# A depthwise causal convolution moved from per-tap diagonal matrices to a layout of 32 channels by 4 token phases

## The chip, the cores and the metric

The kernel runs on the 8 cores of one Trainium2 chip. A core has TensorE (PE, matrix products into eight PSUM banks), VectorE (DVE), ScalarE (ACT), GpSimd (POOL) and SyncE (SP); each follows its own instruction list and waits on semaphores. In this kernel POOL issues the loads of the weights and SP all other transfers; the sixteen DMA engines of the core move both. The metric is the device time of the slowest core in microseconds, the median of several executions.

## The reference, cut to what matters

A residual block over `x` (2 sequences of 4096 tokens, 2048 channels): a half-step SwiGLU feed-forward layer, a token mixer, a second feed-forward layer and a final norm. The change lies in the mixer, and in it mainly in the convolution branch:

```python
CONV_K = 31; W_CONV = 1024; POOL_WINDOWS = (2, 4, 8, 16)
proj = n @ w_in                                  # 7168 columns
a, g = jnp.split(proj[..., :2048], 2, axis=-1)
a = a * sigmoid(g)                               # GLU, 1024 channels
a = depthwise_causal_conv(a, conv_w) + conv_b    # 31 taps, one filter per channel
a = silu(layer_norm(a, ln_a_g, ln_a_b))          # norm over the 1024 channels of a token
y_a = a @ w_a_out + b_a_out
v = proj[..., 2048:3072]                         # four groups of 256 channels
mixed = trailing_mean(v, window) - v             # windows 2, 4, 8, 16
y_b = (per-group linear map of mixed + b_b_group) * ls_b
mix = (sigmoid(gate_a) * y_a + sigmoid(gate_b) * y_b) @ w_out
```

## The kernel before, in words

Each core has 1024 tokens of one sequence and a halo of 32 tokens before them, T = 1056 in all; nothing passes between cores. Activations lie with channels on the 128 partitions and tokens along a partition. The residual `hT` is in 32 bits, the normalised `nT` in bf16, and the region `U` and, during the mixer, also `hT` are used again for other tiles: `spill` (L530) writes `hT` to DRAM ahead of the mixer and `reload` (L534) brings it back. The weights stream through a ring of ten slots (L294).

The order of the work is that in which the Python code calls `Sched.add`. Every engine executes its own operations in that order, and the scheduler only derives the waits from the byte ranges that an operation reads and writes. Hence an operation that waits holds up everything behind it on its engine. All matmuls go through the helper on L247, all ACT operations through L257, the DVE ones through L261 (two tensors), L266, L272 (scalar and two tensors), L275 (copy) and L278 (reciprocal).

The mixer has these stages. The GLU units: for each of 8 chunks of 128 channels two projections of 16 matmuls per token block (352 tokens, TB3), a sigmoid on ACT and a product on DVE into `Babf`; the first three chunks are split, two token blocks early and the third late (`split_head`). Then six pool units: a projection, copied to `Bv` by ACT, shifted additions and a mean on DVE into `Bmx`. There is one `Bv[0]`, so the copies of a pool unit wait until DVE has finished with the pool unit before. Then the convolution: for a chunk, `build_diag` makes 31 diagonal 128x128 matrices, one for each tap, and for each half of 512 tokens 31 matmuls accumulate a shifted `Babf` in one bank; ACT writes the result (`Bcv`) and its square (`Bsqm`). Then the statistics of the layer norm: products of `Bcv` (32-bit) and `Bsqm` with matrices of 1/1024, for two halves, each in a bank of its own. Then, for each half, a pool unit on PE, and on DVE and ACT the root, the reciprocal, two passes over 8 chunks and a silu into `Bz`, and the additions of that pool unit. Last the gate loop over 16 output chunks: per half 16 + 16 matmuls for two gates, 2 from `Bmx`, 8 from `Bz`; then `w_out`.

Of the kernel before, what the change touches and what calls it, by code (L numbers as in the profile page):

```python
# [10 lines left out]
P = 128  # L11
# [18 lines left out]
C_CB = 224  # L30
C_LG = 232
C_LB = 240
C_BA = 248
C_BB = 264
C_LS = 280
C_CW = 296
C_HM = 544
C_CNT = 545
C_ID = 609
NPP = 737  # L40
# [95 lines left out]
def build_nc():  # L136
# [13 lines left out]
    w2_out = nc.dram_tensor("w2_out", [KC, P, NH, P], F32, kind="ExternalInput").ap()  # L150
    hscr = nc.dram_tensor("hscr", [KC, P, TOWN], F32, kind="Internal").ap()
# [4 lines left out]
    with es:  # L156
# [26 lines left out]
        dma_sems = {"pp": sem("sem_pp"), "o": sem_o, "cb": sem("sem_cb")}  # L183
# [41 lines left out]
        Btf = uview(7392, 1, 16, F32)  # L225
        Bm = uview(0, KC, TOWN, BF16)
# [309 lines left out]

        def mixer():
            halves = [(0, 512), (512, 1024)]

            def glu_evict(c, bks, blks):  # L540
                for (ba, bg), (x, y) in zip(bks, blks):
                    w = y - x
                    ti = tctr[0] % 4
                    tctr[0] += 1
                    op_act(tmp[:, ti, 0:w], psum[bg][:, 0:w], AF.Sigmoid, [psr(bg)], [Btmp.r(ti, 0, w)])
                    op_tt(Babf.ap3[:, c, x:y], psum[ba][:, 0:w], tmp[:, ti, 0:w], ALU.mult,
                          [psr(ba), Btmp.r(ti, 0, w)], [Babf.r(c, x, y)])
                    if x == 0:
                        op_ts(Babf.ap3[:, c, 0:HALO], Babf.ap3[:, c, 0:HALO], pp[:, C_HM:C_HM + 1], None, ALU.mult, None,
                              [Babf.r(c, 0, HALO), Bpp.r(0, C_HM, C_HM + 1)], [Babf.r(c, 0, HALO)])  # L550

            def build_diag(c):
                Bd = Bdgs[c % 2]
                for k in range(31):
                    sc_ap = pp[:, C_CW + c * 31 + k:C_CW + c * 31 + k + 1]
                    rd = [("identb", 0, 1), Bpp.r(0, C_CW + c * 31 + k, C_CW + c * 31 + k + 1)]
                    if k % 3 != 0:
                        op_ts(Bd.ap3[:, k, :], identb[:], sc_ap, None, ALU.mult, None, rd, [Bd.r(k)])
                    else:
                        op_act(Bd.ap3[:, k, :], identb[:], AF.Identity, rd, [Bd.r(k)], scale=sc_ap)  # L560

            def pool_mm(c):
                sl = fill_kc(w_in[16 + c])
                vp = slot_view(sl, KC, P)
                for (x, y) in TB3:
                    w = y - x
                    bk = new_bank()
                    mm_group(bk, vp, lambda kc: nT[:, kc, x:y], lambda kc: Bn.r(kc, x, y), w, KALL, sl)
                    op_act(Bv.ap3[:, 0, x:y], psum[bk][:, 0:w], AF.Copy, [psr(bk)], [Bv.r(0, x, y)])

            def pool_dve(c):
                g = c // 2
                op_ts(Bv.ap3[:, 0, 0:HALO], Bv.ap3[:, 0, 0:HALO], pp[:, C_HM:C_HM + 1], None, ALU.mult, None,
                      [Bv.r(0, 0, HALO), Bpp.r(0, C_HM, C_HM + 1)], [Bv.r(0, 0, HALO)])
                cur = 0
                for lvl in range(g + 1):
                    sh = 1 << lvl
                    nxt = 1 if cur != 1 else 2
                    op_tt(Bv.ap3[:, nxt, 16:T], Bv.ap3[:, cur, 16:T], Bv.ap3[:, cur, 16 - sh:T - sh], ALU.add,
                          [Bv.r(cur, 16 - sh, T)], [Bv.r(nxt, 16, T)])  # L580
                    cur = nxt
                op_stt(Bmx.ap3[:, c, :], Bv.ap3[:, cur, HALO:T], 1.0 / POOL_W[g], Bv.ap3[:, 0, HALO:T], ALU.mult, ALU.subtract,
                       [Bv.r(cur, HALO, T), Bv.r(0, HALO, T)], [Bmx.r(c)])
# [373 lines left out]
```

How the kernel before makes its waits and increments, by code:

```python
        def run_engine(ename, eng):  # L838
            ops = S.ops[ename]
            for i, op in enumerate(ops):
                for (key, val) in op["waits"]:
                    if key[0] == "e":
                        eng.wait_ge(sem_e[key[1]], S.msnum[key[1]][val])
                    else:
                        eng.wait_ge(dma_sems[key[1]], val)
                ins = op["emit"](eng)
                if op["dma"] is not None:
                    ins.then_inc(dma_sems[op["dma"]], 16)
                elif op["ms"]:
                    ins.then_inc(sem_e[ename], 1)
# [18 lines left out]
            @block.sync  # L869
            def _(e):
                run_engine("sp", e)
                e.wait_ge(sem_o, n_out)
```

## Time and profile before

| | |
|---|---|
| median of 3 runs | 2764.68 us (2763.49 to 2860.2) |
| profiled execution, its time | 2762.93 us |
| span of its slowest core (core 6) | 2761.4 us |
| spans of all cores | 2760.2 to 2761.4 us |
| mean granted TensorE clock by core | 0.974 to 0.994 |
| busy share of PE, DVE, ACT, POOL | 95%, 33%, 15%, 11% |
| convolution, first to last matmul | 1251.9 to 1359.1 us |

The profile shows one execution. Busy time is counted per engine; "idle before" is the time that an engine sat waiting ahead of an instruction, with what ended it. The timeline merges neighbouring instructions of one kind: the length runs from the first start to the last end, and "x96" is their count. A 32-bit matmul is recorded as two instructions. A granted clock of 1.00 is 2.4 GHz and 0.50 is 1.2 GHz.

### The profile page before, as it was taken

How to read it: one execution, taken by the hardware profiler on the slowest of the kernel's cores; microseconds unless marked ns; L12 is line 12 of the kernel's file. 1: busy time of each engine (PE TensorE's matmuls, PEld its weight loads, DVE VectorE, ACT ScalarE, POOL GpSimd, SP SyncE). 2: the span in 40 equal slices, each digit the busy share in tenths (PEclk: the TensorE clock that was granted, in tenths of full speed). 3: DMA queues.
4: the chain of work that ended last, by engine and by line, in shares of the span. 5: the costliest groups of instructions: out<-in, count | busy, mean ns of one | idle time of the engine just before them, and what ended most of it. 6: DMA issues, size and time to landing. Idle time of an engine off the chain costs nothing.

```text
span 2761.4 us, 38066 instructions; the slowest of 8 cores (2760.2 to 2761.4 us)
## 1 busy us (share of the span) xinstructions
PE 2612.7 (95%) x14880; PEld 1425.6 (52%) x14880; DVE 921.1 (33%) x1391; ACT 419.6 (15%) x737; POOL 290.1 (11%) x543
## 2 busy tenths in 40 slices
PE   1489999999999999999979999999999999999997
PEld 1256666666666665664434444444444444444445
DVE  4234445444454337234172222450012100120026
ACT  3210000010001014214231111250000000000013
POOL 1111111111111100000000110000000000000002
PEclk9999999999999999999989999999999999999998
DMA  9999999899998956640045556355444444444435
GB/s 232 170 163 148 148 157 155 131 147 148 157 155 130 146 107 129 111 71 17 1 91 85 86 88 130 54 87 83 76 77 76 77 76 77 77 76 77 67 63 157
DMA packets 89838, 296.98 MB, mean 108 GB/s; under 512 B 9792, under 2 KB 15936, under 8 KB 89536
## 3 DMA queue, kind: packets, MB, share of 16 engines
q0 software_dynamic: 75744, 259.29, 59.5%
q1 hardware_dynamic: 13920, 35.25, 3.8%
q8 instruction: 123, 2.02, 0.3%
q14 instruction: 51, 0.42, 0.1%
HBM read 536.99 MB, written 16.78 MB: 201 GB/s over the span
## 4 chain that ended last, share of the span: by engine, by line
PE 88%; DMA 5%; DVE 3%; ACT 2%; issue 1%; POOL 0%; DVEq 0%; SPq 0%; ACTq 0%; POOLq 0%
PE ps L247 88%; DMA ring<-w_ada 4%; ACT nT L257 1%; DVE U L261 1%; DMA hT<-xT 1%; DVE hT L261 1%; DVE hT L272 0%; ACT L257 0%; DVE rs L278 0%; POOL ring L294 0%; ACT rs L257 0%; DVE tmp L278 0%; ACT tmp L257 0%; DVEq L843 0%; DVE tmp L261 0%
## 5 line engine op out<-in xcount | busy, mean ns | idle before, releaser
L247 PE MATMUL ps<-nT,ring 128*128 128x352 bf16 (+1 forms) x9216 | 1662.0, 343 | 34.0 <-DVE tmp L275 18.0
L247 PEld LDWEIGHTS ps<-nT,ring 128*128 128x128 bf16 x9216 | 903.3, 98 | 777.8 <-issue 48.7
L247 PE MATMUL ps<-U,ring 128*128 128x352 bf16 (+3 forms) x4480 | 799.0, 339 | 0.0
L247 PEld LDWEIGHTS ps<-U,ring 128*128 128x128 bf16 x4480 | 436.6, 98 | 351.4 <-issue 0.8
L257 ACT ACTIVATE tmp<-ps 128x352 f32<-128x352 f32 (+1 forms) x308 | 162.1, 530 | 1845.3 <-PE ps L247 1833.3
L261 DVE TENSOR_TENSOR U<-tmp,ps 128x352 bf16<-128x352 f32 (+1 forms) x220 | 128.8, 587 | 906.2 <-PE ps L247 894.0
L272 DVE SCALAR_TENSOR_TENSOR hT<-ps,ghT,hT 128x352 f32<-128x352 f32 (+3 forms) x288 | 183.0, 636 | 361.4 <-PE ps L247 361.4
L361 DVE SCALAR_TENSOR_TENSOR ring<-ring,rs 128x2048 bf16<-128x2048 bf16 x112 | 253.0, 2284 | 1.4 <-DMA ring<-w_adaD 1.4
L294 POOL DMA_DIRECT2D ring<-w_in x232 | 123.3, 534 | 1019.9 <-PE ps L247 989.4
L294 POOL DMA_DIRECT2D ring<-w_out x118 | 62.7, 531 | 587.2 <-PE ps L247 561.9
L294 POOL DMA_DIRECT2D ring<-w_adaD x112 | 59.6, 532 | 544.5 <-PE ps L247 489.3
L272 DVE SCALAR_TENSOR_TENSOR tmp<-ps,pp_sb,tmp 128x512 f32<-128x512 f32 x64 | 47.8, 750 | 194.4 <-ACT tmp L257 176.2
L257 ACT ACTIVATE nT<-hT 128x512 bf16<-128x512 f32 (+4 forms) x138 | 79.3, 583 | 199.8 <-DVE hT L272 190.6
L247 PE MATMUL ps<-U,hT 128*128 128x512 bf16 x496 | 107.4, 379 | 0.0
L261 DVE TENSOR_TENSOR U<-U,nT 128x352 f32<-128x352 f32 (+2 forms) x90 | 63.3, 703 | 73.0 <-ACT nT L257 71.2
L257 ACT ACTIVATE nT<-U,adaT,gsT 128x512 bf16<-128x512 f32 (+3 forms) x80 | 70.3, 905 | 103.8 <-DVE U L261 103.3
L247 PEld LDWEIGHTS ps<-U,hT 128*128 128x128 bf16 x496 | 48.1, 97 | 59.0
L247 PE MATMUL ps<-scb,ring 128*128 128x1 bf16 x512 | 17.8, 165 | 53.6 <-DMA ring<-w_ada 47.6
L261 DVE TENSOR_TENSOR U<-hT,rs 128x512 f32<-128x512 f32 (+3 forms) x80 | 63.7, 809 | 8.6 <-ACT nT L257 7.6
L247 PEld LDWEIGHTS ps<-scb,ring 128*128 128x128 bf16 x512 | 16.3, 104 | 63.7 <-issue 63.7
L266 DVE TENSOR_SCALAR hT<-identb,pp_sb 128x128 bf16<-128x128 bf16 x160 | 33.3, 252 | 44.1 <-PE ps L247 43.7
L247 PE MATMUL ps<-U,ones32D 128*128 128x352 f32 (+1 forms) x16 | 8.3, 647 | 41.3 <-DVE U L261 41.3
(53 smaller groups left out, 407.9 us busy)
## 6 DMA issues: line engine op xcount, KB each, us to landing
ring<-w_in POOLq DMA_DIRECT2D x232, 512.0 KB, 7.3
ring<-w_adaD POOLq DMA_DIRECT2D x112, 512.0 KB, 7.9
ring<-w_out POOLq DMA_DIRECT2D x80, 512.0 KB, 6.8
ring<-w_ada POOLq DMA_DIRECT2D x32, 512.0 KB, 23.8
ring<-w_out POOLq DMA_DIRECT2D x38, 384.0 KB, 5.9
hT<-xT SPq DMA_DIRECT2D x4, 2112.0 KB, 21.2
hscr<-hT SPq DMA_DIRECT2D x16, 512.0 KB, 9.4
hT<-hscr SPq DMA_DIRECT2D x16, 512.0 KB, 8.9
```

Source lines behind the costliest of these rows:

```text
L247: e.matmul(o, l, r, start=st, stop=sp, skip_group_check=sk),
L257: return e.activation(o, i, f, **kw)
L261: S.add(eng, lambda e, o=out_ap, a=in0, b=in1, p=op: e.tensor_tensor(o, a, b, p), reads=reads, writes=writes)
L266: return e.tensor_scalar(o, a, x, None, p0)
L272: e.scalar_tensor_tensor(o, a, s, b, p0, p1), reads=reads, writes=writes)
L294: S.add("pool", lambda e, o=dst, i=src: e.dma_start(out=o, in_=i, max_dma_last_dim=8192), reads=first_rd, writes=[(("ring", s), eoff * 2, ...
L361: e.scalar_tensor_tensor(o, a, 1.0, b, ALU.mult, ALU.mult, accum_out=acc),
```

## The change

A phase is a residue of the token number modulo 4. The host now stores the tokens of a core ordered by phase, halo and own tokens each for themselves, and undoes this in the output; nothing else in the kernel depends on the order of tokens. `glu_evict` writes a chunk of `Babf` so that each phase with its 8 halo tokens is one run of 264; for that a block of 352 tokens is cut at the borders of the phases. When a chunk is complete, `to_phase` issues 16 transfers on SP's queue, each of 32 partitions by 264 elements: a block of `Bx4` has 32 channels by 4 phases on its partitions. With this, 31 taps on 4 phases are 9 shifts of one token group, each with a full 128x128 matrix (`Bw`, made on DVE by `build_w`, four products of 1152 elements per chunk, from weights that one transfer brings). A chunk of 128 channels has four blocks of 9 matmuls with 256 columns each, 36 in place of 62 with 512 columns.

The sums for the norm are no longer made by matmuls over all chunks: DVE adds the results and their squares of each pair of blocks into `acc_s` and `acc_q`, and `ln_stats` folds them and sums over partitions with one 32-bit matmul, placed in the middle of pool unit 7. `ln_apply` normalises a chunk in two DVE operations of 1024 elements and four silus into `Bz4`, and `from_phase` brings it back with 16 transfers of 32 partitions by 256 elements on SP into `Bz`. The units alternate in a written order (P pool, C convolution, G GLU). The gates of the first two output chunks move ahead of the loop, with their sigmoids kept in `Bsig` and `tmp`. The pool units work on four blocks (288, 256, 256, 256 tokens, TB4), and a shift by one or two tokens is two additions there, over phases.

On PE, the piece from the last GLU unit to the first product with `Bz` is this before (`ones` and `ones_ln` are the matrices of 1/1024; a matmul from `hT` with `ring` reads `Bmx`, one from `U` with `ring` reads `Bz`):

```order
L247 MATMUL ps<-nT,ring 128x352 x928
L247 MATMUL ps<-U,hT 128x512 x496
L247 MATMUL ps<-hT,ones 128x512 x8
L247 MATMUL ps<-U,ones_ln 128x512 x8
L247 MATMUL ps<-hT,ones 128x512 x8
L247 MATMUL ps<-U,ones_ln 128x512 x8
L247 MATMUL ps<-nT,ring 128x352 x96
L247 MATMUL ps<-nT,ring 128x512 x32
L247 MATMUL ps<-hT,ring 128x512 x2
L247 MATMUL ps<-U,ring 128x512 x8
```

And now, from the end of pool unit 6 over the last convolution unit (36 matmuls), with pool unit 7 around the statistics:

```order
L260 MATMUL ps<-nT,ring 128x256 x48
L260 MATMUL ps<-hT,U 128x256 x36
L260 MATMUL ps<-nT,ring 128x288 x16
L260 MATMUL ps<-nT,ring 128x256 x16
L260 MATMUL ps<-rs,oblk 128x512
L260 MATMUL ps<-nT,ring 128x256 x32
L260 MATMUL ps<-nT,ring 128x512 x128
L260 MATMUL ps<-hT,ring 128x512 x2
L260 MATMUL ps<-U,ring 128x512 x8
```

Between the statistics and the first product with `Bz` there are now 162 other matmuls.

On SP's queue, the rows from the last transfers of `to_phase` into those of `from_phase` (L576 and L583; a row with a wait is the first transfer of a chunk); before, nothing stood between the spills and the reloads:

```order
L576 DMA hT<-U 32x264 [waits sem_act,sem_dve]
L576 DMA hT<-U 32x264 x15
L583 DMA U<-hT 32x256 [waits sem_dve,sem_xi0,sem_act,sem_pe]
L583 DMA U<-hT 32x256 x15
L583 DMA U<-hT 32x256 [waits sem_dve,sem_pe,sem_act,sem_xi1]
L583 DMA U<-hT 32x256 x15
L583 DMA U<-hT 32x256 [waits sem_act,sem_xi2]
L583 DMA U<-hT 32x256 x15
```

There are 128 transfers of each kind, and only the first of each sixteen has waits of its own.

On DVE, the last additions of pool unit 6, the sums of convolution unit 7, the statistics and the passes of `ln_apply` now stand in this order:

```order
L274 TENSOR_TENSOR U<-U 128x4x256
L285 SCALAR_TENSOR_TENSOR hT<-U 128x1024
L274 TENSOR_TENSOR U<-U,pp_sb 128x16
L274 TENSOR_TENSOR hT<-U 128x4x4
L274 TENSOR_TENSOR rs<-rs,hT 128x512
L274 TENSOR_TENSOR rs<-rs,U 128x512
L274 TENSOR_TENSOR rs<-rs 128x256 x2
L288 COPY rs<-ps 128x256
L274 TENSOR_TENSOR rs<-rs 128x256
L274 TENSOR_TENSOR rs<-ps,rs 128x256
L291 RECIPROCAL rs<-rs 128x256
L274 TENSOR_TENSOR hT<-hT,rs 128x1024 x16
```

The two rows of sums on 512 elements stand twice there (once for each pair of blocks) and are shown once. The sums are behind the pool additions, and everything of the norm is behind the sums.

The diff, cut:

```diff
+NPH = 4
+OWN = TOWN // NPH
+PHW = T // NPH
+HPH = HALO // NPH
+CHB = P // NPH
+NBLK = WC // CHB
+NM = 9
...
-        Bsqm = Bz
-        Bcv = hview(0, 8, TOWN, F32)
-        Bmx = hview(8192, 8, TOWN, BF16)
-        Bdgs = (hview(12288, 31, P, BF16), hview(14272, 31, P, BF16))
+        Bw = uview(8448, 5, NM * P, BF16)
+        Bsq = uview(8448 + 2880, 2, 2 * OWN, F32)
+        Bsig = [uview(1024 * (i + 1), 1, TOWN, F32) for i in range(3)]
+        Bx4 = hview(0, NBLK, PHW, BF16)
+        Bz4 = hview(0, NBLK, OWN, BF16)
+        By = hview(4224, NBLK, OWN, F32)
+        Bmx = hview(12416, 8, TOWN, BF16)
...
+            def to_phase(c):
+                for j in range(NPH):
+                    for p in range(NPH):
+                        S.add("sp", lambda e, o=Bx4.ap3[p * CHB:(p + 1) * CHB, NPH * c + j, :],
+                              i=Babf.ap3[j * CHB:(j + 1) * CHB, c, p * PHW:(p + 1) * PHW]: e.dma_start(out=o, in_=i),
+                              reads=[Babf.r(c)], writes=[Bx4.rr(NPH * c, NPH * c + NPH)], dma=("xi", c))
+
+            def from_phase(c):
+                for j in range(NPH):
+                    for q in range(NPH):
+                        S.add("sp", lambda e, o=Bz.ap3[j * CHB:(j + 1) * CHB, c, q * OWN:(q + 1) * OWN],
+                              i=Bz4.ap3[q * CHB:(q + 1) * CHB, NPH * c + j, :]: e.dma_start(out=o, in_=i),
+                              reads=[Bz4.rr(NPH * c, NPH * c + NPH)], writes=[Bz.r(c)], dma=("zo", c))
...
+                    for (a, b, o) in segments(x, y):
+                        op_tt(Babf.ap3[:, c, o:o + b - a], psum[ba][:, a - x:b - x], tmp[:, ti, a - x:b - x], ALU.mult,
+                              [psr(ba), Btmp.r(ti, a - x, b - x)], [Babf.r(c, o, o + b - a)])
+                    if y == T:
+                        to_phase(c)
...
+            def build_w(c):
+                for blk in range(NPH * c, NPH * c + NPH):
+                    wb = blk % 5
+                    n = NM * NPH
+                    op_tt(Bw.ap3[:, wb, :].rearrange("p (a b) -> p a b", a=n),
+                          id32[:].unsqueeze(1).to_broadcast([P, n, CHB]),
+                          Bcw.ap3[:, 0, blk * n:(blk + 1) * n].unsqueeze(2).to_broadcast([P, n, CHB]), ALU.mult,
+                          [("id32", 0, 1), Bcw.r(0, blk * n, (blk + 1) * n)], [Bw.r(wb)])
...
+            def conv(c):
+                for pr in range(2 * c, 2 * c + 2):
+                    bk = new_bank()
+                    for i in range(2):
+                        blk = 2 * pr + i
+                        wb = blk % 5
+                        for m in range(NM):
+                            op_mm(psum[bk][:, i * OWN:(i + 1) * OWN], Bw.ap3[:, wb, m * P:(m + 1) * P],
+                                  Bx4.ap3[:, blk, m:m + OWN], m == 0, m == NM - 1,
+                                  reads=[Bw.r(wb), Bx4.r(blk)], writes=[psr(bk)])
+                    for i in range(2):
+                        blk = 2 * pr + i
+                        bias = pp[:, C_CB + blk:C_CB + blk + 1]
+                        rd = [psr(bk), Bpp.r(0, C_CB + blk, C_CB + blk + 1)]
+                        src_ap = psum[bk][:, i * OWN:(i + 1) * OWN]
+                        op_act(By.ap3[:, blk, :], src_ap, AF.Identity, rd, [By.r(blk)], bias=bias)
+                        op_act(Bsq.ap3[:, pr % 2, i * OWN:(i + 1) * OWN], src_ap, AF.Square, rd,
+                               [Bsq.r(pr % 2, i * OWN, (i + 1) * OWN)], bias=bias)
+                    yv = By.ap3.rearrange("p a b -> p (a b)")
+                    if pr == 1:
+                        op_tt(acc_s, yv[:, 0:512], yv[:, 512:1024], ALU.add, [By.rr(0, 4)], [Brs.r(0, 0, 512)])
+                        op_tt(acc_q, Bsq.ap3[:, 0, :], Bsq.ap3[:, 1, :], ALU.add, [Bsq.rr(0, 2)], [Brs.r(0, 512, 1024)])
+                    elif pr > 1:
+                        op_tt(acc_s, acc_s, yv[:, 512 * pr:512 * pr + 512], ALU.add,
+                              [Brs.r(0, 0, 512), By.rr(2 * pr, 2 * pr + 2)], [Brs.r(0, 0, 512)])
+                        op_tt(acc_q, acc_q, Bsq.ap3[:, pr % 2, :], ALU.add,
+                              [Brs.r(0, 512, 1024), Bsq.r(pr % 2)], [Brs.r(0, 512, 1024)])
...
+            def pool_mm(c, hook=None):
                 sl = fill_kc(w_in[16 + c])
                 vp = slot_view(sl, KC, P)
-                for (x, y) in TB3:
-                    w = y - x
+                for i, (x, y) in enumerate(TB4):
...
+                    if i == 1 and hook is not None:
+                        hook()
...
+            def ln_stats():
+                op_tt(rs[:, 0:256], rs[:, 0:256], rs[:, 256:512], ALU.add, [Brs.r(0, 0, 512)], [Brs.r(0, 0, 256)])
+                op_tt(rs[:, 256:512], mu, rl, ALU.add, [MU_R, RL_R], [Brs.r(0, 256, 512)])
+                bk = new_bank()
+                op_mm(psum[bk][:, :], oblk[:], rs[:, 0:512], True, True,
+                      reads=[("oblk", 0, 1), Brs.r(0, 0, 512)], writes=[psr(bk)])
+                op_copy(mu, psum[bk][:, 0:256], [psr(bk)], [MU_R])
+                op_tt(rl, mu, mu, ALU.mult, [MU_R], [RL_R])
+                op_tt(rl, psum[bk][:, 256:512], rl, ALU.subtract, [psr(bk), RL_R], [RL_R])
+                op_act(rl, rl, AF.Sqrt, [RL_R], [RL_R], bias=EPS)
+                op_recip(rl, rl, [RL_R], [RL_R])
+
+            def ln_apply(c):
+                yc = By.ap3[:, NPH * c:NPH * c + NPH, :]
+                yr = By.rr(NPH * c, NPH * c + NPH)
+                op_tt(yc, yc, mu.unsqueeze(1).to_broadcast([P, NPH, OWN]), ALU.subtract, [yr, MU_R], [yr])
+                op_tt(yc, yc, rl.unsqueeze(1).to_broadcast([P, NPH, OWN]), ALU.mult, [yr, RL_R], [yr])
+                for blk in range(NPH * c, NPH * c + NPH):
+                    op_act(Bz4.ap3[:, blk, :], By.ap3[:, blk, :], AF.Silu,
+                           [By.r(blk), Bpp.r(0, C_LG + blk, C_LG + blk + 1), Bpp.r(0, C_LB + blk, C_LB + blk + 1)], [Bz4.r(blk)],
+                           bias=pp[:, C_LB + blk:C_LB + blk + 1], scale=pp[:, C_LG + blk:C_LG + blk + 1])
+                from_phase(c)
...
+            for step in "P0 C0 P1 C1 G3 C2 P2 G4 C3 P3 G5 C4 P4 G6 C5 G7 C6 P5 P6 C7".split():
+                c = int(step[1])
+                if step[0] == "P":
+                    if c == 0:
+                        build_w(0)
+                    pool_mm(c)
+                    pool_dve(c)
+                elif step[0] == "G":
+                    sa = fill_kc(w_in[c])
+                    sg = fill_kc(w_in[8 + c])
+                    glu_evict(c, pair_mm(sa, sg, TB3, False), TB3)
+                else:
+                    conv(c)
+                    if c < 7:
+                        build_w(c + 1)
+
+            pool_mm(7, ln_stats)
...
-                for (a, b) in halves:
-                    bk = new_bank()
-                    for k in range(31):
-                        op_mm(psum[bk][:, :], Bd.ap3[:, k, :], Babf.ap3[:, c, 2 + k + a:2 + k + b], k == 0, k == 30,
-                              reads=[Bd.r(k), Babf.r(c, 2 + k + a, 2 + k + b)], writes=[psr(bk)])
...
-            lnb = []
-            for (a, b) in halves:
-                bm = new_bank()
-                bq = new_bank()
-                lnb.append((bm, bq))
-                for c in range(8):
-                    op_mm(psum[bm][:, :], ones32[:], Bcv.ap3[:, c, a:b], c == 0, c == 7,
-                          reads=[("ones32", 0, 1), Bcv.r(c, a, b)], writes=[psr(bm)])
-                for c in range(8):
...
+                ln_apply(c)
+            pool_dve(7)
...
+            for d in range(2):
+                for k in range(2):
+                    sl = fill_kc(w_in[24 + 16 * k + d])
+                    for hi in range(2):
+                        gate_mm(k, hi, sl, *sig_place(d, k, hi))
```

The additions of a pool unit (`pool_dve`) keep their meaning and now run over the phase views.

## Rows read from the trace of the kernel before

**Rows 1.** Page, part 1: busy us (share of the span) xinstructions, by engine.
```profile
PE 2612.7 (95%) x14880; PEld 1425.6 (52%) x14880; DVE 921.1 (33%) x1391; ACT 419.6 (15%) x737; POOL 290.1 (11%) x543
```

**Rows 2.** Windows: stretch, length, busy by engine, clock, DMA share, GB/s.
```profile
core 6: us, PE busy (x) PEld busy (x) DVE busy (x) ACT busy (x) POOL busy (x), PEclk, DMA share, GB/s
1100.00:1250.00 150.00, 148.06 (x985) 95.79 (x984) 49.15 (x102) 34.97 (x70) 12.19 (x23) 1.00 0.52 92
1250.00:1359.00 109.00, 109.00 (x510) 49.28 (x509) 36.57 (x150) 42.56 (x110) 0.53 (x1) 1.00 0.04 8
...
1376.00:1430.00 54.00, 34.80 (x185) 18.05 (x183) 38.83 (x49) 24.05 (x31) 3.70 (x7) 0.84 0.28 63
1430.00:1703.00 273.00, 273.00 (x1267) 123.74 (x1266) 74.94 (x101) 36.87 (x63) 30.19 (x57) 1.00 0.55 90
```

**Rows 3.** Groups by form, PE: xcount, busy us, mean ns, idle before.
```profile
L247 PE MATMUL ps<-U,hT 128*128 128x512 bf16 x496 | 107.4, 379 | 0.0
...
L247 PE MATMUL ps<-hT,ones 128*128 128x512 f32 x32 | 14.1, 592 | 0.0
```

**Rows 4.** Timeline after the convolution: start, length us, operation xcount [idle before].
```profile
1359.14 7.03 PE L247 MATMUL ps<-hT,ones 128*128 128x512 f32 x16
...
1376.33 14.48 PE L247 MATMUL ps<-nT,ring 128*128 128x352 bf16 x96
...
1384.23 1.28 ACT L257 ACT_TABLE_LOAD   x1
...
1386.25 3.35 DVE L278 RECIPROCAL tmp<-tmp 128x512 f32<-128x512 f32 x1 [17.49 <-ACT tmp L257]
1389.52 11.21 DVE L261 TENSOR_TENSOR hT<-hT,tmp 128x512 f32<-128x512 f32 x16
...
1408.84 8.49 PE L247 MATMUL ps<-nT,ring 128*128 128x512 bf16 x32 [18.03 <-DVE tmp L275]
...
1419.33 7.07 PE L247 MATMUL ps<-nT,ring 128*128 128x512 bf16 x32
...
1429.72 6.63 PE L247 MATMUL ps<-nT,ring 128*128 128x512 bf16 x30 [1.17 <-ACT tmp L257]
```

**Rows 5.** Timeline near the end, PE: twelve matmuls of 192 columns.
```profile
2736.14 1.15 PE L247 MATMUL ps<-U,ring 128*128 128x192 bf16 x12
```

**Rows 6.** Groups by form, DVE and ACT, same columns as Rows 3.
```profile
L261 DVE TENSOR_TENSOR U<-U 128x1040 f32<-128x1040 f32 x20 | 24.9, 1243 | 14.8 <-ACT U L257 13.4
...
L261 DVE TENSOR_TENSOR U<-U,nT 128x352 f32<-128x352 f32 x45 | 23.6, 525 | 26.9 <-ACT nT L257 26.1
...
L261 DVE TENSOR_TENSOR U<-U,nT 128x512 f32<-128x512 f32 x30 | 20.8, 692 | 28.1 <-ACT nT L257 28.1
...
L257 ACT ACTIVATE U<-hT,pp_sb 128x512 bf16<-128x512 f32 x16 | 12.8, 812 | 5.9 <-DVE hT L261 5.3 <-DVE U L266 0.6
...
L257 ACT ACTIVATE nT<-U,adaT,gsT 128x352 bf16<-128x352 f32 x16 | 10.0, 673 | 4.9 <-DVE U L261 4.9
...
L278 DVE RECIPROCAL rs<-rs 128x320 f32<-128x320 f32 x1 | 2.2, 2155 | 0.9 <-ACT rs L257 0.9
...
L278 DVE RECIPROCAL rs<-rs 128x192 f32<-128x192 f32 x1 | 1.3, 1347 | 0.0
```

**Rows 7.** Timeline of SP's queue in narrow windows: start, length us, transfers issued.
```profile
1.07 0.38 SPq L307 DMA_DIRECT2D pp_sb<-pp  x1
...
1.51 0.97 SPq L309 DMA_DIRECT2D hT<-xT  x2
...
2752.08 5.90 SPq L754 DMA_DIRECT2D outT<-hT  x11
```

**Rows 8.** Tile hscr: ns of one issue, minimum/median/maximum, first and last start.
```profile
L534 SPq DMA_DIRECT2D hT<-hscr x16: 319/320/770, 1419.3 to 1702.8; - x16
```

**Rows 9.** Page, part 6: xcount, KB each, median us from issue to landing.
```profile
outT<-hT SPq DMA_DIRECT2D x16, 96.0 KB, 1.9
```

More of the change, by code:

```diff
@@ L29 @@
 C_GF = 208
[L30 to L40, printed above, removed]
+C_BA = 224
+C_BB = 240
+C_LS = 256
+C_HM = 272
+C_CNT = 273
+C_CB = 337
+C_LG = 369
+C_LB = 401
+C_ID = 433
+NPP = 465
+NPH = 4
[5 more added lines that the diff above has]
+NM = 9
 NSLOT = 10
@@ L190, in build_nc @@
             dma_sems[("rl", i)] = sem("sem_rl%d" % i)
+        for i in range(8):
+            dma_sems[("xi", i)] = sem("sem_xi%d" % i)
+            dma_sems[("zo", i)] = sem("sem_zo%d" % i)
         S = Sched()
@@ L535, in reload, with phases, segments @@
                   reads=[("hscr", d, d + 1)], writes=[Bh.r(d, 0, T)], dma=("rl", d))
+        def phases(ap):
+            return ap.rearrange("p (q u) -> p q u", q=NPH)
+        def segments(x, y):
+            out = []
+            for q in range(NPH):
+                lo = HALO + q * OWN
+                a, b = max(x, lo), min(y, lo + OWN)
+                if a < b:
+                    out.append((a, b, q * PHW + HPH + a - lo))
+            return out
+        HM_AP = pp[:, C_HM:C_HM + 1]
+        HM_R = Bpp.r(0, C_HM, C_HM + 1)
+        TB4 = [(0, HALO + OWN)] + [(HALO + q * OWN, HALO + (q + 1) * OWN) for q in range(1, NPH)]
         def mixer():
             halves = [(0, 512), (512, 1024)]
+            S.add("pool", lambda e: e.dma_start(out=Bcw.ap3[:, 0, :], in_=cwp, max_dma_last_dim=8192),
+                  writes=[Bcw.r(0)], dma="cw")
+            def to_phase(c):
[6 more added lines that the diff above has]
+                for j in range(NPH):
+                    for q in range(NPH):
+                        S.add("sp", lambda e, o=Bz.ap3[j * CHB:(j + 1) * CHB, c, q * OWN:(q + 1) * OWN],
+                              i=Bz4.ap3[q * CHB:(q + 1) * CHB, NPH * c + j, :]: e.dma_start(out=o, in_=i),
+                              reads=[Bz4.rr(NPH * c, NPH * c + NPH)], writes=[Bz.r(c)], dma=("zo", c))
             def glu_evict(c, bks, blks):
@@ L908, in _prep_inputs, with ph @@
     }
+    cwz = np.zeros((NPH, CHB, NBLK, NM, NPH), dtype=np.float32)
+    for p in range(NPH):
+        for m in range(NM):
+            for q in range(NPH):
+                k = NPH * m + p - q - 2
+                if 0 <= k < 31:
+                    cwz[p, :, :, m, q] = conv_w[k].reshape(NBLK, CHB).T
+    shared["cwp"] = cwz.reshape(P, NBLK * NM * NPH)
+    def ph(v):
+        return np.tile(np.asarray(v, dtype=np.float32).reshape(NBLK, CHB).T, (NPH, 1))
     in_maps = []
```

172 lines of the change are left out of this document (78 added, 94 removed).

## The prediction, made before the changed kernel ran

> **What bounds the kernel now.** I began with the page's engine totals: PE is busy 95% of the span and no other engine above 33% [rows 1], so what counts is PE's work and PE's waits. Then I cut the mixer into windows [rows 2]. From 1100 to 1250 us (GLU and pool units) PE is full; from 1250 to 1359 us (convolution) it is full too, with DMA nearly silent; from 1376 to 1430 us it is busy for 34.8 of 54 us, and the granted clock is 0.84; from 1430 us on it is full again. So there are two things to gain: the convolution's matmuls, and the hole of some 19 us after the norm's statistics. The groups by form price the matmuls [rows 3], the timeline shows the hole [rows 4]: one gap of 18.03 us, ended by DVE's copy of the second half's statistics out of its bank (PE needs the bank again), and one of 1.17 us. What replaces this hole depends on a resource that matters little before: how fast SP can issue transfers [rows 7, 8].
>
> **The sum, part by part.** It is made against the profiled execution (2762.9 us, 1.8 us under the median of 2764.7); the 1.5 us around its span stay.
>
> *Convolution.* 496 matmuls of 512 columns take 107.4 us [rows 3], 216.5 ns each. Now 8 x 36 = 288 of 256 columns. Twelve of 192 columns start within 1.15 us [rows 5], under 96 ns each, so a matmul with a new matrix still follows its columns there; from 216.5 ns and that I take 109 ns for 256. 288 x 0.109 = 31.4 us: **-76.0**. If it paid per matmul and not per column, it would be 62 us (rival 6). The DVE and ACT work on matrices is off PE's path; its successor is costed below.
>
> *Statistics.* The four products stand from 1359.14 to 1376.33 us, 17.2 us [rows 4]. A 32-bit product of 512 columns costs 14.1/16 = 0.88 us [rows 3], and one is left: **-16.3**.
>
> *Old hole.* 18.03 + 1.17 [rows 4]: **-19.2**. The slow matmuls after it (32 in 8.49 us at 1408.84, against 7.07 us at 1419.33, so 1.4 us) will come again after the new hole and cancel.
>
> *Pool and GLU units, gates.* The same columns in another order: 16 x (122.5 + 3 x 109) ns = 7.2 us for a pool unit, and 96 matmuls for two units took 14.48 us before [rows 4]. Nothing. The transfer of 0.6 MB with the convolution's weights stands on POOL's queue between weight loads, in a stretch with half of the DMA idle [rows 2]. Nothing, at most 2 us if it delays the first load.
>
> *Alternation.* A cycle of convolution, pool and GLU unit takes PE 3.9 + 7.2 + 14.3 = 25.4 us. For DVE, 352 elements cost 525 ns and 512 cost 692 [rows 6], so 1.04 ns per element: 0.43 us for 256, 1.23 for 1024, 1.36 for 1152. Then the sums are 4 x 0.69 = 2.8 us, the matrices 4 x 1.36 = 5.4, the pool additions 4.4 to 7, the GLU products in pieces 2.2: 15 to 17 us. DVE has room, and each consumer comes at least one pool unit (7.2 us) after its producer. `to_phase` is 16 issues on SP per chunk, some 6 us by the price below, and the first is wanted two late GLU blocks and one pool unit (17 us) after its chunk is complete. Nothing; rival 2 is what it costs if DVE's prices double.
>
> *First new wait.* Convolution unit 6 is followed by P5, P6 and C7 without a GLU unit. With the end of C6 at zero, DVE makes sums and matrices until 8.4, then P5's additions (5.6 and gaps) until 14.4; P6's copies need `Bv` and end at 15.9; P6's additions (7.2) end at 23.1, C7's sums (3.0) at 26.1, the folds (0.9) at 27.0. PE reaches the statistics at 7.2 + 7.2 + 3.9 + 3.7 = 22.0. **+5.0**, and **+1.4** in case the clock falls in it as after the old hole.
>
> *Second new wait.* The first product with `Bz` needs all eight chunks back. From the start of the statistics matmul: the matmul 0.9; copy, square, subtraction 3 x 0.43 and gaps, 1.6; table load 1.28 [rows 4]; root 0.6; reciprocal of 256 elements 1.75, between 1347 ns for 192 and 2155 for 320 [rows 6]; gap 0.1; two passes 2.55; table load 1.28; four silus of 0.59, from 673 ns for 352 and 812 for 512 [rows 6], 2.4. The first transfer can be issued after 12.4 us. A chunk then follows every 2.55 us, but needs 16 issues, so SP sets the pace if an issue costs over 0.16 us. With k for one issue, the last of 128 starts at 12.4 + 127k, takes 0.35 and lands 1.9 us later [rows 9]. PE covers this with the statistics, half a pool unit (32 x 109 ns), eight gate groups of 16 (32 take 6.9 us, rows 4) and the products with `Bmx`: 0.9 + 3.5 + 27.6 + 0.4 = 32.4 us. The wait is 127k - 17.7.
>
> For k there are three prices. An issue itself lasts 0.32 us [rows 8]. Without a wait between them, the next starts some 0.06 us after the end: 1.07 + 0.38 and then 1.51 [rows 7]. That makes 0.37, and the inputs' large loads 0.5. The last eleven stores, each with a wait of its own, take (5.90 - 0.35)/10 = 0.55 [rows 7]. A transfer of 32 partitions is no larger than any of these, and fifteen of sixteen have no wait, so I stay near the lower end: k = 0.39, and the wait is **+31.8**. The ends are 29.3 (0.37) and 52.1 (0.55).
>
> The rows show stores 0.55 us apart landing 1.9 us after issue: landings overlap, so I charge the landing once. The Trainium skill ("DMA: Bandwidth & Descriptors", Rules for kernel authors) says that transfers under 64 KB pay mostly overhead and should be joined into one; these have 16 KB, and with its fixed cost of about 2 us for each in turn (an estimate from that page's Anatomy of one DMA) the wait would be over 230 us. The overlap in the rows speaks against that reading, and rival 5 prices it.
>
> *Sum:* -76.0 - 16.3 - 19.2 + 5.0 + 1.4 + 31.8 = -73.3, so 2762.9 - 73.3 = **2689.6 us**, 2.7% under the median. Two per cent is about what a measurement can tell from no change; it is reached at 2709.4 us, which is k = 0.55.
>
> **The rivals.**
>
> 1. *As summed* (0.58): 2690; with k from 0.30 to 0.55 it is 2678 to 2710.
> 2. *DVE sets the pace of the alternation* (0.13). If operations on phase views and on broadcast operands cost twice the rows, DVE needs some 31 us in a cycle of 25.4. Five cycles with a GLU unit lose 5.6 us each, 28 in all: 2718. For it: everything is in order on DVE, and a late sum holds the next unit's evictions. Against: only 36.6 us of DVE in the convolution's 109 [rows 2], and 1040 elements at shifted addresses cost 1243 ns, no more than their count [rows 6].
> 3. *The transfers hardly cost* (0.12). With k under 0.15, DVE sets the pace and the second wait is about 1 us: 2659. Against: every row of SP has at least 0.32.
> 4. *The issues are slower* (0.09), k from 0.55 to 0.9, as behind large loads in the rings of the DMA engines: 2710 to 2755.
> 5. *The other side: small transfers one after the other* (0.06). If SP's queue starts one only when the last has landed, k is the landing, 1.9 us [rows 9]: the second wait is 127 x 1.9 - 17.7 = 224 us, and the 128 transfers of `to_phase` end some 250 us after the first late GLU block, where PE comes to C7 after 14.7 + 5 x 14.3 + 7 x (7.2 + 3.9) = 164, 86 us late: 2762.9 - 105.1 + 224 + 86 = 2968. The gain is gone from k of about 1.0, and from 1.3 it is over 2% slower. Against: the eleven stores.
> 6. *The convolution is not halved per matmul* (0.02): at 216 ns for 256 columns 31 us of the 76 are not there: 2721. Against: the 192-column row.
>
> **How the numbers follow.** The forecast is that of rival 1, 2690. Rivals 1 to 3 and 6 lie between 2659 and 2721, 0.85 of the chance, so the range is 2658 to 2722; it leaves out most of 4, and 5. Faster by over 2% (under 2709.4): rival 3 and nearly all of 1, 0.70. Within 2%: 2, 4, 6 and the rest of 1, 0.24. Slower: 5, 0.06.
>
> **What would show it.** In the changed profile: 288 matmuls from `hT` and `U` with 256 columns, 31 us busy; one `oblk` product with an idle of about 5 us before it, ended by DVE; no idle in the alternation; on SP's queue 128 issues from `hT` to `U` in a row at 0.37 to 0.45 us, over some 50 us; on PE one idle of about 32 us before the first product with `Bz`, ended by a transfer into `U`, and the half clock behind it. Wrong would be: an idle of more than 3 us in each cycle (rival 2), a `Bz` wait ended by ACT or DVE (rival 3), or issues over 0.55 us apart (4 and 5).

## The result, and the profile after

The changed kernel takes 2744.95 us in the median of 20 executions (from 2731.9 us), the kernel before 2764.3 us beside it; the ratio is **0.992, 95% interval 0.990 to 0.994**. The forecast was 2690 us and its range ended at 2722, so it was wrong: the change brings about a quarter of what was forecast. Executions in which a whole die ran at a lower clock are left out of ratios here.

The other executions lie in groups: eight at 2731.9 to 2733.9 us, four at 2744.1 to 2745.6, three at 2757.6 to 2760.1. The profiled one took 2744.75 us and holds two kinds of core: core 7 spans 2724.0 us, core 5 2742.9. The forecast's steps are read on core 7, and what sets core 5 apart afterwards. First its waits of PE (total us, times, longest):

```profile
PE ps L260 <- DMA U<-hT: 58.7, 7, 9.9
...
PE ps L260 <- DMA hT<-U: 9.6, 2, 9.0
...
PE ps L260 <- DVE rs L274: 3.8, 1, 3.8
```

The first is the wait for `Bz`, forecast as 31.8 us. The second, for the inputs of convolution units, 9.0 us of it for the first (C0), was forecast as nothing. The third is the wait for DVE's sums, forecast as 5.0. The groups by form, core 7 (count, busy us, mean ns, idle before):

```profile
L260 PE MATMUL ps<-hT,U 128*128 128x256 bf16 x288 | 35.4, 285 | 9.6 <-DMA hT<-U 9.6
```

These answer to [rows 3]: 107.4 us of convolution are 35.4, and 32 products of statistics are one. Next SP's queue on core 7 (start, length, transfers) and the durations of the rows of `from_phase` (ns, minimum/median/maximum), which answer to [rows 7, 8]:

```profile
1129.29 162.75 SPq L576 DMA_DIRECT2D hT<-U  x128
1321.70 81.28 SPq L583 DMA_DIRECT2D U<-hT  x128
```
```profile
L583 SPq DMA_DIRECT2D U<-hT x128: 507/575/954, 1321.7 to 1402.4; - x128
...
DMA to landing us min/median/max: 1.7/1.8/5.5
```

The issue itself lasts 0.575 us, not the 0.32 of [rows 8], and (81.28 - 0.58)/127 = 0.635 us pass from start to start. A transfer lands 1.8 us after its issue, so the landings overlap. PE stands in step with it, one chunk at a time. Its timeline on core 7, where [rows 4] show before:

```profile
1309.26 1.10 PE L260 MATMUL ps<-rs,oblk 128*128 128x512 f32 x2 [3.82 <-DVE rs L274]
1310.20 31.28 PE L260 MATMUL ps<-nT,ring 128*128 128x256 bf16 x160
...
1341.75 0.38 PE L260 MATMUL ps<-U,ring 128*128 128x512 bf16 x1
...
1393.85 0.58 PE L260 MATMUL ps<-U,ring 128*128 128x512 bf16 x1 [9.39 <-DMA U<-hT]
1404.35 0.58 PE L260 MATMUL ps<-U,ring 128*128 128x512 bf16 x1 [9.91 <-DMA U<-hT]
...
1405.58 3.62 PE L260 MATMUL ps<-U,ring 128*128 128x512 bf16 x8
...
1409.79 1.89 PE L260 MATMUL ps<-U,ring 128*128 128x512 bf16 x8
```

One matmul, then 9.9 us of idle: the 16 issues of the next chunk. The eight products after it take 3.62 us where they take 1.89 at full clock.

The other wait, near 1150 us: PE's timeline, POOL's (weights into the ring), and the windows of all engines (as in [rows 2]), core 7:

```profile
1125.68 17.20 PE L260 MATMUL ps<-nT,ring 128*128 128x352 bf16 x130 [0.22 <-ACT nT L270]
1151.88 6.65 PE L260 MATMUL ps<-hT,U 128*128 128x256 bf16 x36 [9.00 <-DMA hT<-U]
...
1165.57 4.11 PE L260 MATMUL ps<-hT,U 128*128 128x256 bf16 x36
```
```profile
1126.53 1.05 POOL L307 DMA_DIRECT2D ring<-w_in  x2 [41.05 <-PE ps L260]
...
1143.42 0.53 POOL L307 DMA_DIRECT2D ring<-w_in  x1 [6.67 <-PE ps L260]
```
```profile
1128.00:1152.00 24.00, 15.00 (x117) 11.20 (x116) 10.25 (x18) 2.66 (x8) 2.63 (x5) 0.89 0.99 175
1152.00:1290.00 138.00, 138.00 (x1056) 104.20 (x1055) 78.05 (x116) 37.25 (x96) 8.44 (x16) 0.98 0.35 63
```

The end of the split head frees seven slots of the ring at once; POOL sends for 7 x 512 KB, and the DMA engines are full (0.99) from 1128 to 1152 us. In this stretch `to_phase` issues chunk 0. Landing times by stretch (us, minimum/median/maximum, for the 16 transfers of chunk 0, and for the 98 issued from 1149.6 us on):

```profile
L576 SPq DMA_DIRECT2D hT<-U x16: 567/584/848, 1129.3 to 1139.0; - x16
...
DMA to landing us min/median/max: 5.7/10.1/12.6
...
L576 SPq DMA_DIRECT2D hT<-U x98: 507/575/1615, 1149.6 to 1290.9; - x98
...
DMA to landing us min/median/max: 1.8/2.1/6.6
```

So chunk 0 arrives 10 us of issues and 10 to 12.6 us of landing after its first issue at 1129.29 us, where PE has other work only until 1142.88. C0 starts 9.0 us late and at half clock (6.65 us in place of 4.11). In the second window PE is busy for all of its 138 us: the alternation itself costs nothing.

### The profile page after: what moved, and what is told of

Same layout as the page of the kernel before. It is cut to its first block, busy times and chain, and to the rows that moved or that the text cites. A ratio compares the mean times of both kernels' runs of the same rounds, so it can differ in the third digit from the quotient of the medians.

```text
span 2742.9 us, 37634 instructions; the slowest of 8 cores (2724.0 to 2742.9 us)
## 1 busy us (share of the span) xinstructions
PE 2547.7 (93%) x14754; PEld 1417.4 (52%) x14754; DVE 937.8 (34%) x1308; ACT 401.6 (15%) x710; POOL 289.6 (11%) x544
## 3 DMA queue, kind: packets, MB, share of 16 engines
q0 software_dynamic: 75888, 259.59, 58.7%
## 4 chain that ended last, share of the span: by engine, by line
PE 85%; DMA 5%; SPq 3%; DVE 2%; ACT 2%; issue 2%; POOL 0%; DVEq 0%; ACTq 0%; POOLq 0%
PE ps L260 85%; DMA ring<-w_ada 4%; SPq L583 3%; ACT nT L270 1%; DVE U L274 1%; DMA hT<-xT 1%; DMA hT<-U 1%; DVE hT L285 0%; DVE rs L291 0%; SPq L576 0%; ACT L270 0%; ACT rs L270 0%; POOL ring L307 0%; DVE hT L274 0%; ACT tmp L270 0%
## 5 line engine op out<-in xcount | busy, mean ns | idle before, releaser
L260 PE MATMUL ps<-nT,ring 128*128 128x352 bf16 (+2 forms) x9344 | 1678.6, 342 | 14.9 <-ACT nT L270 10.2
L260 PEld LDWEIGHTS ps<-nT,ring 128*128 128x128 bf16 x9344 | 920.0, 99 | 758.0 <-issue 75.4
L260 PE MATMUL ps<-hT,U 128*128 128x256 bf16 x288 | 35.2, 284 | 10.6 <-DMA hT<-U 10.6
L274 DVE TENSOR_TENSOR U<-id,U 128x1152 bf16<-128x1152 bf16 x32 | 41.2, 1350 | 0.0
L260 PEld LDWEIGHTS ps<-hT,U 128*128 128x128 bf16 x288 | 29.1, 101 | 16.0 <-issue 10.8
```

Source lines behind the costliest of these rows:

```text
L260: e.matmul(o, l, r, start=st, stop=sp, skip_group_check=sk),
L274: S.add(eng, lambda e, o=out_ap, a=in0, b=in1, p=op: e.tensor_tensor(o, a, b, p), reads=reads, writes=writes)
```

## The experiments

**The price of an issue.** The changed kernel with ten rows of 16 transfers more, set in the second feed-forward layer, each row of another kind (during the first two rows the DMA share is 0.10):

```diff
+            for i in range(16):
+                S.add("sp", lambda e, o=Bpb.ap3[32:64, i, :], a=Bpb.ap3[0:32, 30, :]: e.dma_start(out=o, in_=a), reads=SRC, writes=[Bpf.rr(0, 16)], dma=("pr", 0))
...
+            for i in range(16):
+                S.add("sp", lambda e, o=pscr[i, 0:32], a=Bpb.ap3[0:32, 30, :]: e.dma_start(out=o, in_=a), reads=SRC, writes=[("pscr", 0, 16)], dma=("pr", 5))
```

> The changed kernel with ten bursts of 16 extra transfers of zeros in the second feed-forward layer (q 18 of its input projection), whose results nothing reads; each burst has its own source line, and all are issued back to back. It prices one issue: 32 partitions by 264 bf16 within SBUF to other partitions (as the changed kernel does), to the same partitions, the same bytes as 32-bit elements, 128 partitions, 128 and 32 partitions to DRAM, both back from DRAM, and the first form from ACT's and from POOL's queue. Theory 'within SBUF': every burst on SP inside SBUF has a median issue of about 0.58 us whatever its partitions and type, every burst to or from DRAM about 0.32. Rival 'few partitions': 32 partitions cost 0.58 also to and from DRAM, 128 partitions cost 0.32 also within SBUF. Rival 'two-byte elements': only the 32-bit burst is at 0.32, and all bf16 bursts at 0.58. Rival 'busy rings': all bursts here are near 0.35, since little else is in the rings.

Durations of the issue in its trace (ns, minimum/median/maximum): 32 partitions by 264 within SBUF, the same with 32-bit elements, 128 partitions within SBUF, 32 partitions to DRAM and from it, and the first again on ACT and on POOL:

```profile
L487 SPq DMA_DIRECT2D U<-U x16: 512/575/577, 2150.7 to 2159.9; - x16
...
L491 SPq DMA_DIRECT2D U<-U x16: 507/575/582, 2172.8 to 2182.0; - x16
...
L493 SPq DMA_DIRECT2D U<-U x16: 464/586/1372, 2183.8 to 2194.2; - x16
...
L497 SPq DMA_DIRECT2D pscr<-U x16: 332/418/420, 2208.3 to 2215.2; - x16
...
L501 SPq DMA_DIRECT2D U<-pscr x16: 317/418/420, 2226.6 to 2233.4; - x16
...
L503 ACTq DMA_DIRECT2D U<-U x16: 593/597/605, 2235.4 to 2244.8; - x16
...
L505 POOL DMA_DIRECT2D U<-U x16: 496/498/518, 2247.4 to 2254.7; - x16
```

The first of these rows and the one to DRAM on SP's queue (start, length, transfers):

```profile
2150.70 9.78 SPq L487 DMA_DIRECT2D U<-U  x16
...
2208.32 7.25 SPq L497 DMA_DIRECT2D pscr<-U  x16
```

What costs in a row on SP is that source and destination are both in SBUF: 0.575 against 0.418 us, whatever the partitions and the element, and as much in this quiet stretch as in `from_phase`. From start to start it is (9.78 - 0.58)/15 = 0.61 against (7.25 - 0.42)/15 = 0.46 us. In a row without waits, DRAM costs 0.42, more than the 0.32 of the reloads [rows 8] that was expected here. An issue that stands alone is cheaper in both kinds: 0.465 us within SBUF in the run with one transfer a chunk on both ways.

**One transfer a chunk on the way back**, with the same bytes; the permutation, and so the right place of the channels, is left out.

```diff
-                for j in range(NPH):
-                    for q in range(NPH):
-                        S.add("sp", lambda e, o=Bz.ap3[j * CHB:(j + 1) * CHB, c, q * OWN:(q + 1) * OWN],
-                              i=Bz4.ap3[q * CHB:(q + 1) * CHB, NPH * c + j, :]: e.dma_start(out=o, in_=i),
+                S.add("sp", lambda e, o=Bz.ap3[:, c, :],
+                      i=Bz4.ap3[:, NPH * c:NPH * c + NPH, :].rearrange("p a b -> p (a b)"): e.dma_start(out=o, in_=i),
```

> The way back (from_phase) is one transfer of 128 partitions by 1024 elements for a chunk in place of sixteen: the same bytes, 8 issues in place of 128, with the permutation left out. Theory 'SP's issues set the second wait': the wait before the products with Bz, 54 to 59 us now, falls to 0 to 6 us, DVE's and ACT's pace, and the time to 2670 to 2685. Rival 'the bytes or the landing set it': the wait stays above 40 us and the time above 2715.

It took 2666.9 and 2668.7 us, a little under the range expected, ratio 0.965 [0.963, 0.968]. SP's queue and PE's wait for C0:

```profile
1325.76 16.31 SPq L581 DMA_DIRECT2D U<-hT  x8
```
```profile
PE ps L260 <- DMA hT<-U: 10.4, 1, 10.4
```

No wait for `Bz` is left. Against the lowest eight executions of the changed kernel, around 2732.5 us, 65 us hung on 120 issues. C0's wait stays.

**One transfer a chunk on both ways** (the same edit in `to_phase` as well).

> As the run before, and also the way in (to_phase) is one transfer of 128 partitions by 1056 elements for a chunk, the permutation left out. Theory 'issues': the wait of 9 to 11 us before the first convolution unit goes too, and the time is 2655 to 2675, 10 to 14 us under the run before. Rival 'landing behind the weights': the first transfers land late because weight loads fill the rings of the DMA engines, so at least 5 us of that wait stay, and the time is within 5 us of the run before.

2655.2 to 2656.3 us, ratio 0.961 [0.959, 0.963]; C0's wait is gone too, for 12 us more. The transfers of the first three chunks (8 in all) still landed late:

```profile
L574 SPq DMA_DIRECT2D hT<-U x3: 464/465/527, 1132.1 to 1140.1; - x3
...
DMA to landing us min/median/max: 9.0/9.5/10.1
```

One late landing of 9 to 10 us fits under the 13.6 us that PE has from the first issue on; 16 issues and a late landing do not. So neither of the two prices that were set against each other was the whole cause.

**The way around by DRAM**, with the permutation: each chunk is written whole to DRAM and read by four transfers, on the way back the reverse.

```diff
+                zv = zs[c].rearrange("(j k) (q u) -> q k j u", j=NPH, q=NPH)
+                for q in range(NPH):
+                    S.add("sp", lambda e, o=zv[q], i=Bz4.ap3[q * CHB:(q + 1) * CHB, NPH * c:NPH * c + NPH, :]:
+                          e.dma_start(out=o, in_=i),
+                          reads=[Bz4.rr(NPH * c, NPH * c + NPH)], writes=[("zs", c, c + 1)], dma=("zw", c))
...
+                S.add("sp", lambda e, o=Bz.ap3[:, c, :], i=zs[c]: e.dma_start(out=o, in_=i),
+                      reads=[("zs", c, c + 1)], writes=[Bz.r(c)], dma=("zo", c))
```

> The whole computation, with the permutation made over DRAM: on the way in one transfer of 128 partitions out and four back of 32 partitions by 4 runs of 264; on the way back four of 32 partitions by 4 runs of 256 out and one of 128 partitions in, read one chunk later. 80 issues in place of 256. Theory 'issues': with 0.35 to 0.65 us for an issue SP needs 1.8 to 3.3 us for a chunk against 2.55 on DVE, so the second wait is 3 to 12 us, and the time 2670 to 2695. Rival 'latency': the two landings through DRAM for each chunk hold SP's queue, so a chunk takes 5 us or more and the wait stays above 25 us: 2700 or more.

2686.9 to 2702.2 us, ratio 0.974 [0.971, 0.977], faster than both kernels. PE's waits on its slowest core:

```profile
PE ps L264 <- DMA U<-zs: 14.4, 5, 3.8
PE ps L264 <- DMA hT<-xs: 13.6, 1, 13.6
```

Ten issues in place of 32 for a chunk, each twice through memory: the second wait falls by three quarters, though not to the 3 to 12 us expected, and C0's grows.

**The weights held back.** In the changed kernel the first fill after the split head, and every one behind it on POOL, waits until chunks 0 and 1 have been moved.

```diff
-                first_rd = [Bh.r(11)] if not slot_used else []
+                first_rd = [Bh.r(11)] if not slot_used else list(hold_rd)
...
+                    if c == 3:
+                        hold_rd.append(Bx4.rr(0, 8))
```

> The changed kernel with one wait more: the first fill of the ring of wide weights after the split head, and with it every later fill behind it on POOL, waits until chunks 0 and 1 lie in phase layout. Theory (C0's wait is the landing of its small transfers behind seven weight loads of 512 KB): the first 32 transfers of the permutation land in about 2 us each instead of a median of 10, PE's wait before C0 of 9.0 to 10.6 us falls to 0 to 2, G3 may wait 0 to 3 us for its weights, and the time is 8 to 12 us below the changed kernel's, 2720 to 2726 us by its least disturbed runs of 2732. Rival (SP's issue of the 16 transfers at 0.65 us sets it): the wait stays at 7 us or more and the time within 3 us of the changed kernel's. The wait before the first product with the conv's output stays at 54 to 59 us in both.

2722.7 to 2733.7 us, median 2724.2, ratio 0.986 [0.985, 0.988]. PE's timeline, and the landing of chunk 0's transfers:

```profile
1128.60 17.20 PE L260 MATMUL ps<-nT,ring 128*128 128x352 bf16 x130 [0.18 <-ACT nT L270]
1145.64 4.11 PE L260 MATMUL ps<-hT,U 128*128 128x256 bf16 x36
...
1162.53 2.55 PE L260 MATMUL ps<-nT,ring 128*128 128x352 bf16 x16 [1.64 <-DMA ring<-w_in]
```
```profile
L577 SPq DMA_DIRECT2D hT<-U x16: 578/591/1239, 1132.2 to 1141.7; - x16
...
DMA to landing us min/median/max: 1.8/1.8/2.7
```

C0 starts at once and at full clock, its issues no faster than before; two waits for weights come to 2.7 us, and the wait before the product stays at 59.2 us. The late landing behind the weights is what the 10 us of issues did not fit with: without it they fit under PE's work.

**Both together**: by DRAM, the weights held back, and each chunk read back two chunks after its writes, so that SP does not stand before a read.

> The version of e4_bounce (both permutations by way of DRAM, 5 and 5 transfers a chunk) with the wait of e5_hold before the first fill after the split head, and with each chunk's read back from DRAM issued two chunks after its writes instead of one. The whole computation. If the landing behind the weights is the cost, C0's wait falls from 13.6 us to 0 to 3; SP no longer stands before a read of what it has just written, so the wait before the product falls from 14.4 us to 6 to 11: 2670 to 2682 us, against 2687 to 2690 for e4_bounce. If SP's time per issue is all that counts, neither wait moves by more than 3 us and the time stays at 2684 to 2690.

2671.7, 2674.6 and three at 2689.9 to 2691.9 us, where 2670 to 2682 were expected; ratio 0.971 [0.968, 0.974], against 2763 to 2765 of before. By its two lowest runs it is the best whole version here; by its median, 2689.9, it is no better than the version by DRAM (2689.3). C0's wait is gone; before the product 8.0 us are left on core 5 and 15.9 on the slowest core, where I expected 6 to 11. The upper three have a pair of cores at 2687 to 2690 us and the rest near 2666: a spread like that of the clock, below, though no trace of these three was kept.

**Without the alternation**: the version by DRAM, all GLU units, then seven pool units, then the convolution.

> e4_bounce without the alternation: G3 to G7, then P0 to P6, then C0 to C7, each in its own stage. What the alternation is worth, beside cheap transfers. Theory (DVE's sums and the building of the weights, together about 8.3 us for a unit of conv whose products take 3.9 us, set the pace of a stage of conv alone): PE waits some 25 to 35 us more for DVE inside the conv, C0's wait of 13.6 us for its transfers goes, and the time is 2695 to 2710 us. Rival (the five buffers of weights, built ahead during the pool stage, cover it): DVE waits under 8 us and 2672 to 2680 us.

2715.8 to 2719.1 us, above the range that I had given the theory. PE in the convolution:

```profile
1261.12 4.11 PE L264 MATMUL ps<-hT,U 128*128 128x256 bf16 x36
1273.60 5.94 PE L264 MATMUL ps<-hT,U 128*128 128x256 bf16 x36 [8.38 <-DVE U L278]
```

Alone, each unit after the first waits for DVE to make its matrices and runs below full clock (5.94 us here in place of 4.11): the seven waits come to 34.3 us. The alternation is what hides DVE; with equal transfers it is worth about 28 us, although it pays 13.6 us before C0 that this order does not.

**Only a long idle stretch.** The kernel before with 78 transfers of 17 KB within SBUF, for which the first product with the second half of `Bz` waits. Its computation is whole.

```diff
+            for n in range(2):
+                for i in range(39):
+                    q = 32 * (1 + i // 13)
+                    S.add("sp", lambda e, o=Bst.ap3[q:q + 32, i % 13, :], a=Bst.ap3[0:32, 13, :]: e.dma_start(out=o, in_=a),
+                          reads=[Bz.r(0, 512, 1024), Bst.r(13)], writes=[Bst.rr(0, 13), ("stall", 0, 1)], dma=("st", n))
```

> The kernel before, whole, with 78 transfers of 17 KB more within SBUF on SP, in two bursts around the end of the last silu, for which the first product with the conv's output waits: an idle stretch of PE of about 45 us more, and nothing else. It asks whether a long idle stretch alone brings the changed kernel's spread between cores. Theory (after an idle stretch of that length the granted clock of some cores stands at 0.81 for 40 to 70 us where the others stand at 1.00): spans of the cores 8 to 20 us apart in one run and runs between 2805 and 2830 us. Rival (the spread belongs to the changed conv and its half-empty products, not to the stall): the cores' spans within 4 us of each other and all runs within 4 us, near 2809 us.

2809.4, 2835.2 and 2837.0 us. In the profiled execution (2835.2) cores 4 and 5 span 2833.6 and 2833.7 us, the others 2804.9 to 2807.9. Windows after the stretch, first core 5, then core 7 (length, PE busy and count, granted clock, DMA share, GB/s):

```profile
1480.00:1600.00 120.00, 120.00 (x459) 0.81 0.44 74
...
1640.00:1700.00 60.00, 60.00 (x278) 1.00 0.46 72
...
1480.00:1600.00 120.00, 120.00 (x557) 1.00 0.52 94
```

A kernel whose spans lay within 1.2 us of each other gets a spread like the changed kernel's from an added idle stretch, in two of the three runs; in the third the spans lie within 4 us. The spread and the upper times are larger than the theory had them: 0.81 of the clock for some 160 us on two cores costs 0.19 x 160 = 30 us; the spans differ by 28.

**A quarter of the transfers from another queue.** The changed kernel, block 3 of each chunk issued by ACT on the way back:

```diff
-                        S.add("sp", lambda e, o=Bz.ap3[j * CHB:(j + 1) * CHB, c, q * OWN:(q + 1) * OWN],
+                        S.add("act" if j == 3 else "sp", lambda e, o=Bz.ap3[j * CHB:(j + 1) * CHB, c, q * OWN:(q + 1) * OWN],
```

> The changed kernel, whole, in which 32 of the 128 transfers of from_phase (those of block 3 of each chunk) are issued by ACT, right behind the chunk's silus, and 96 by SP: the same transfers, bytes and partitions, only another issuer for a quarter of them. Theory (the 0.64 us that one queue's issue takes, start to start, is the bound): SP's row ends 20 us earlier, the last transfer lands about 75 us after the statistics instead of 95, PE's wait before the product falls from 54 to 59 us to 36 to 42, and the time from 2732 by its least disturbed runs to 2709 to 2716 us. Rival (what is behind the queues, the engines that move the data, takes 0.64 us a transfer): the wait stays at 53 us or more and the time at 2727 or more.

2714.0 to 2715.8 us, ratio 0.982 [0.979, 0.985]. SP's queue and PE's waits, slowest core:

```profile
1325.60 65.43 SPq L583 DMA_DIRECT2D U<-hT  x96
```
```profile
PE ps L260 <- DMA U<-hT: 21.2, 3, 7.1
PE ps L260 <- ACT U L270: 20.2, 1, 20.2
```

The same transfers, 18 us less: the queue that issues is the bound, not what moves the data. Of the 41.4 us left, 20.2 are now put down to ACT, whose evictions stand behind its issues.

## Why the prediction was wrong

**The step that failed first is k, the price of an issue.** "A transfer of 32 partitions is no larger than any of these", and so 0.39 us: every row that the price came from has one end in DRAM, and the 0.32 us were those of issues that stand apart. The transfers of `from_phase` have both ends in SBUF and follow one another, and this costs 0.575 us and 0.635 from start to start; the bound of 0.55 was too low as well. The probe's row to DRAM goes at 0.46, so of the 0.245 us that k lacked some 0.07 are the row and some 0.18 the second end in SBUF. The form of the step was right: the first issue came 1321.70 - 1309.26 = 12.4 us after the statistics, as summed, and PE's cover was 1342.1 - 1309.26 = 32.9 us (32.4). The stretch until the last chunk is 1404.35 - 1342.1 = 62.2 us (58.7 of waits and six matmuls, whose 1.3 us at full clock the forecast had behind the wait), so the term was too small by 62.2 - 1.3 - 31.8 = 29.1 us. The probe, one transfer a chunk and two queues show the cause from three sides. Of the rivals it is the fourth, given 0.09; its place was right, and its reason (the load in the rings) was not: the price is the same in a quiet stretch.

**The second is "Nothing" for the alternation's transfers.** The sum took 6 us of issue by k and no landing, against 17 us of cover. Measured are 10 us of issue, 10 to 12.6 of landing and 13.6 of cover from the first issue, 9.6 us of wait on core 7 (9.0 before C0, 0.6 before C7) and 2.5 us of half clock. The seven fills that the split head's end sets free were in no term, and with them held back the landing is 1.8 us and C0's wait gone.

With these two the sum is 2689.6 + 29.1 + 9.6 + 2.5 = 2730.8 us, and the lowest eight executions lie at 2731.9 to 2733.9. That it comes so close is in part luck: the terms were read on core 7, and with the 1.5 us around its span of 2724.0 us this core is 5.3 us under the sum, 3.4 of them behind the mixer, where it took less time than before. The rest of the median, some 12 us above the lowest eight, is the clock of a pair of cores, which the sum did not have: in the traced execution 0.81 in place of 1.00 for the 68 us from 1416 to 1484 costs 0.19 x 68 = 13 us.

**What held:** the convolution follows its columns (35.4 us, 2.5 of them C0's half clock, against 31.4 forecast), so rival 6 is out; the statistics and the old hole are gone; the first new wait is 3.8 us on core 7 and 4.6 on core 5 against 5.0; PE is full in the alternation, so rival 2 is out, though without the alternation DVE does set the pace. Transfers overlap: the issue, not the landing, is the step from one to the next, which refutes rival 5.

The Trainium skill ("DMA: Bandwidth & Descriptors", Rules for kernel authors) advises joining small transfers, and says that spreading them over queues saves only issue time. Both agree with the runs here: joining gave 65 us and spreading 18, because the issue time of one queue was what PE waited for.

## What to carry to other kernels

Price a row of transfers by an issue of the same kind, above all by whether both ends are in SBUF, and multiply before trusting a hidden 0.2 us: 128 of them were 30 us. Ask of each transfer that must arrive soon what else starts at that moment; weights that are not needed for a while can wait behind it by one dependency. Here a permutation between partitions was cheaper in few large transfers by way of DRAM (2689 us) than in many small ones within SBUF (2732); PE needs work for the two landings.

## What was not expected of the hardware

On two neighbouring cores the granted clock can stand at 0.81, between the two levels of 1.2 and 2.4 GHz, for some 160 us, while the others run at 1.00. In the changed kernel, core 5 and then core 7 in stretches at full load:

```profile
1318.00:1322.00 4.00, 4.00 (x26) 0.99 0.08 7
1322.00:1352.00 30.00, 30.00 (x116) 0.81 0.48 84
...
1420.00:1480.00 60.00, 60.00 (x230) 0.81 0.55 122
1486.00:1500.00 14.00, 14.00 (x66) 1.00 0.38 62
...
1322.00:1340.00 18.00, 18.00 (x85) 1.00 0.50 84
1420.00:1480.00 60.00, 60.00 (x280) 1.00 0.57 101
```

The level begins before the long idle stretch: at 1322 us, 10 us after PE resumed from its wait of 4.6 us for DVE's sums. It stands on both sides of the stretch and ends near 1485 us. In the kernel before with the added stretch it begins near 1479 us, 8 us after PE resumed, and ends near 1641 us. So the added stretch can bring it, but the long stretch of the changed kernel did not start it there. Nor does its length decide: two queues, with 41 us of waits, showed no such pair in three runs, while the version with both changes, whose trace has no wait for `Bz` over 5.4 us, showed a pair in three of five. One transfer a chunk on both ways had spans within a few us.

The Trainium skill ("TensorE: Matmul & The Clock Gate", Seeing it yourself) describes a limiter at 13/16 of the clock, 0.81, that takes a whole die and holds while the load lasts. The level agrees; here it took two of a die's four cores and ended under full load, after some 160 us in both traces. What starts it, what picks the cores and the length stay open.
